# The first norm's last scalings and the first up unit's eviction and taps change places

### Which function is being tuned?

```python
def trunk_layer(x, ..., p):                       # called for each of 2 layers
    mix, ... = token_mix(x, ...)                  # ends with merged @ w_o
    x1 = layer_norm(ALPHA * x + mix, p['ln1_g'], p['ln1_b'])
    ff, conv_buf = conv_ffn(x1, ...)
    return layer_norm(ALPHA * x1 + ff, p['ln2_g'], p['ln2_b']), ...

def layer_norm(x, g, b):                          # over 1024 channels
    return (x - mean) * rsqrt(var + LN_EPS) * g + b

def conv_ffn(x, past, w_up, conv_w, conv_b, w_down):
    h = x @ w_up                                  # 1024 -> 2 * 2816
    y = conv_b + h[t-2] * conv_w[0] + h[t-1] * conv_w[1] + h[t] * conv_w[2]
    val, gate = y[..., :D_FF], y[..., D_FF:]
    return (gelu(gate) * val) @ w_down
```

### Which lines change?

On ScalarE `finish(3, 1)` moves from ahead of the up loop into `after_act(0)`, behind the eviction of unit A0. On VectorE the six operations `scale(3, 2)` to `scale(3, 7)` move from ahead of the up loop into `after_dve(0)`, behind the four taps of A0. Nothing is added or left out, and no wait is changed.

```diff
@@ act_norm
                 take_mean(4)
                 finish(3, 0)
                 rsqrt(4)
-                finish(3, 1)
 
                 def after(n_u):
                     if n_u == 0:
-                        finish(3, 2)
-                        finish(3, 3)
+                        for q in range(1, 4):
+                            finish(3, q)
                     if n_u == 2:
                         for q in range(4):
                             finish(4, q)
@@ dve_norm
                 scale(3, 0)
                 scale(3, 1)
                 variance(4)
-                for k in range(2, 8):
-                    scale(3, k)
 
                 def after(n_u):
+                    if n_u == 0:
+                        for k in range(2, 8):
+                            scale(3, k)
                     if n_u == 1:
                         for k in range(8):
                             scale(4, k)
```

### What does the profiler show before the change?

The page is one execution under the profiler, slowest core; times in us unless marked ns, Lnnn a source line. Parts: engine busy times, 40 slices in busy tenths (PEclk is TensorE's granted clock), DMA queues, the critical chain, the costliest instruction groups (busy, mean ns, idle before and its releaser), DMA issues.

```text
span 2138.2 us, 35990 instructions; the slowest of 8 cores (2123.4 to 2138.2 us)
## 1 busy us (share of the span) xinstructions
PE 1992.3 (93%) x12127; PEld 993.8 (46%) x12320; DVE 1540.7 (72%) x2064; ACT 1069.6 (50%) x1943; POOL 175.2 (8%) x230
## 2 busy tenths in 40 slices
PE   5899899999899999999978989999997999999996
PEld 2554344444444444444535544444443444444444
DVE  7767467745989899945767865444479899987457
ACT  3644332225866666613355453232377676665224
POOL 4001100000300000000120010000012000000000
PEclk9787899999999999999988989999998999999998
DMA  9326364313343531124282261721222444221142
GB/s 167 77 40 133 77 117 73 84 40 109 138 75 65 83 55 34 25 61 127 101 188 55 63 167 23 149 43 41 83 95 101 84 85 69 40 46 63 41 147 90
DMA packets 112352, 179.26 MB, mean 84 GB/s; under 512 B 45326, under 2 KB 76782, under 8 KB 109068
## 3 DMA queue, kind: packets, MB, share of 16 engines
q0 software_dynamic: 20768, 70.46, 20.5%
q1 hardware_dynamic: 91404, 106.48, 16.1%
HBM read 195.11 MB, written 52.71 MB: 116 GB/s over the span
## 4 chain that ended last, share of the span: by engine, by line
PE 68%; DVE 17%; issue 7%; ACT 4%; DMA 3%; POOL 1%; DVEq 0%; SPq 0%; ACTq 0%; another core or an unknown queue 0%; POOLq 0%
PE ps L2125 24%; PE ps L1443 14%; PE ps L2245 10%; PE ps L1456 6%; PE ps L2228 4%; PE ps L531 2%; PE ps L2118 2%; DVE y L2213 1%; DVE gbf L161 1%; PE ps L487 1%; DMA park<-piece 1%; PE ps L518 1%; DVE xh L1734 1%; PE ps L1617 1%; PE ps L548 1%
## 5 line engine op out<-in xcount | busy, mean ns | idle before, releaser
L2125 PE MATMUL ps<-xb,wup 128*128 128x512 bf16 x2750 | 615.2, 382 | 24.1 <-DVE y L2213 20.3
L2125 PEld LDWEIGHTS ps<-xb,wup 128*128 128x128 bf16 x2816 | 274.1, 98 | 349.3 <-issue 39.8
L2213 DVE SCALAR_TENSOR_TENSOR y<-ps,spm,y 128x1023 f32<-128x1023 f32 (+1 forms) x352 | 429.0, 1275 | 5.0 <-ACT y L2173 3.0
L2245 PE MATMUL ps<-gb,wdn 128*128 128x512 bf16 (+1 forms) x1734 | 323.8, 347 | 1.4
L1469 ACT ACTIVATE th<-ps,halfb 128x512 f32<-128x512 f32 (+1 forms) x240 | 149.1, 623 | 348.2 <-PE ps L1443 334.7
L1443 PE MATMUL ps<-xb,wm 128*128 128x512 bf16 (+1 forms) x1416 | 290.3, 347 | 1.3
L2245 PEld LDWEIGHTS ps<-gb,wdn 128*128 128x128 bf16 x1760 | 157.6, 98 | 166.6
L2173 ACT ACTIVATE y<-ps,spm 128x1024 f32<-128x1024 f32 x176 | 210.4, 1214 | 0.0
L1481 DVE SCALAR_TENSOR_TENSOR mA<-th,ps 128x512 f32<-128x512 f32 (+1 forms) x160 | 97.3, 608 | 137.0 <-PE ps L1456 129.5
L1443 PEld LDWEIGHTS ps<-xb,wm 128*128 128x128 bf16 x1440 | 130.3, 98 | 136.0
L2189 DVE TENSOR_TENSOR gb<-y,y 128x1024 bf16<-128x1024 f32 x88 | 107.8, 1225 | 54.5 <-ACT y L2145 49.9
(11 more groups left out here) (386 smaller groups left out, 2578.7 us busy)
## 6 DMA issues: line engine op xcount, KB each, us to landing
wup<-w_up POOLq DMA_DIRECT2D x44, 512.0 KB, 6.4
wm<-w_m POOLq DMA_DIRECT2D x12, 1088.0 KB, 10.5
res<-xh SPq DMA_DIRECT2D x24, 512.0 KB, 2.7
wdn<-w_dn POOLq DMA_DIRECT2D x22, 512.0 KB, 9.2
xy<-res SPq DMA_DIRECT2D x20, 512.0 KB, 8.5
dz<-zst SPq DMA_DIRECT2D x16, 512.0 KB, 4.7
zf<-dz SPq DMA_DIRECT2D x16, 512.0 KB, 6.1
res<-xy SPq DMA_DIRECT2D x16, 512.0 KB, 2.7
```

The lines of the kernel that those rows point to most:

```text
L2125: x = pe.matmul(slot(nn)[:, 512 * hf:512 * hf + 512], w[:, k, j, :], xb[:, k, c0:c0 + 512], start=k == 0, stop=k == KC - 1)
L2213: tok[j] = V.ok(dve.scalar_tensor_tensor(y, slot(use + j)[:, 0:1024 - sh], taps(ch)[2 - sh], y, ALU.mult, ALU.add), tap_done if sh == 2 el ...
L2245: x = pe.matmul(pb, wdn[:, k, dc * 128:(dc + 1) * 128], gb[:, phys(k), c0:c0 + n], start=k == 0, stop=k == NPAIR - 1)
```

### How long did it take before?

| quantity | value |
|---|---|
| median of 3 runs | 2133.95 us (lowest 2132.45) |
| profiled execution, its own time | 2139.75 us |
| its span on the slowest core | 2138.2 us |
| PE busy | 1992.3 us, 93% |
| VectorE (DVE) busy | 1540.7 us, 72% |
| ScalarE (ACT) busy | 1069.6 us, 50% |
| chain that ended last | PE 68%, DVE 17%, issue 7%, ACT 4%, DMA 3% |
| up products (L2125), PE idle just before them | 24.1 us, of it 20.3 us ended by the taps (L2213) |

### What happened to the run time?

Slower: a run takes 0.57% more time than it did.

The changed kernel took 2151.56 us (median of 6 runs, 2144.25 to 2155.41) beside 2137.88 us for the kernel before (median of its 6 runs). In some executions of either kernel the cores of one die run at a lower granted clock and the time is some per cent longer; the ratios leave these out, the medians do not. The ratio to the kernel before is 1.0057, 95% interval 1.0035 to 1.0079: slower by about half a per cent. On a later occasion, in one session with the kernel before, it took 2145.83 us against 2134.65 us, ratio 1.0051, interval 1.0038 to 1.0065.

The account below looks back on a forecast made before the run. The prediction took VectorE, not TensorE, as the limit at the hand-over. Two new idle gaps delay A1's taps by 5.1 us a layer; twice 5.1 us on 2134 gave 2144 us, range 2134 to 2150.

Parts of the forecast that it names:

- A0's taps, put ahead of the six scalings, start after 2.1 us of idle time: VectorE at the hand-over: free at 575.4 us, idles 2.1 us, then does A0's four taps from 577.5 to 582.4.
- ScalarE evicts A1 only behind its last finish: ScalarE after the six scalings: last finish until 592.9 us, A1's first half evicted at 594.1; VectorE idles another 2.8 us.
- TensorE's gain ahead of A2 would be given back ahead of B0: TensorE at the up units: A2's wait falls from 7.1 to some 0.4 us, but it idles over 9 us at B0.
- the shift passes through undiminished: From A1's taps onward: the 5 us delay reaches TensorE undiminished and stays, since nothing later catches up.
- The strongest case against: Behind A1's taps: slack absorbs the shift, 6.7 us from A2's wait remain in each layer; about 2121 us.
- the last step: Whole kernel: twice 5.1 us on 2134 gives 2144 us, slower by 0.5%.
- A clock explanation: Experiments' rival at B0: TensorE's longer wait and lower clock behind it cause the loss; ratio stays 1.004 or more.

### Why the prediction had the mechanism and the sign right, and the time outside its range

The main cause: the change makes VectorE, which sets the pace at the start of the up units, stand idle twice in each layer, 2.1 us ahead of the taps of the first unit (A0) and 2.9 us ahead of those of the second (A1). This delay of 5.1 to 5.2 us reaches TensorE whole, though TensorE's wait ahead of the third unit (A2) gets shorter, as the wait ahead of the fourth (B0) grows: the first down product starts 10.3 us later over the two layers. The kernel is slower by 0.5% (ratio 1.0051, interval 1.0038 to 1.0065, in the second comparison; 1.0057, 1.0035 to 1.0079, in the first).

- That A0's taps, put ahead of the six scalings, start after 2.1 us of idle time held: 2.07 us, ended by ScalarE's eviction. With two scalings put back into this gap, the first down product came 3.1 us a layer earlier than in the changed kernel.
- That ScalarE evicts A1 only behind its last finish, which now waits for the sixth scaling, held too: 2.86 us of idle time on VectorE. With A1 evicted ahead of the finishes the loss fell by 3.0 us a layer. With both edits together it was gone (ratio 0.9996, interval 0.9986 to 1.0006). The Trainium skill, "PSUM — Partial Sum Buffer", section "Engine vs sequencer instructions", calls the queues of ScalarE, VectorE and GpSimd strict FIFO; the trace agrees, since A1's products were done at 581.99 us and the eviction stood behind the finishes until 595.5.
- That TensorE's gain ahead of A2 would be given back ahead of B0 held: A2's wait, 7.1 us before, was to fall to 0.4 us, and B0 was to wait over 9 us. In 13 of 16 cases (eight cores, two layers) the waits were 0.15 to 0.75 us and 9.5 us; in the other 3, the slowest core's first layer among them, 2.06 and 7.84 us. In those 3 TensorE had reached the end of A1 sooner; B0 began 22.8 us behind the last variance operation of tile 4 there too (22.8 to 23.0 us in all 16), because it is A1's taps that release it.
- That the shift passes through undiminished held: 5.11 us at A1's taps, at A3 and at the first down product. The strongest case against, in which slack behind A1's taps absorbs it and A2's earlier start remains as a gain (2121 us), is refuted by this shift, and by the kernel with both gaps filled: A2 waits only 1.33 us there, and nothing is gained.
- What failed is the last step, "Twice 5.1 us on 2134 is 2144 us", with a range that ended at 2150, against a measured median of 2151.56 us. The loss that it adds was right: 10.3 us against 10.2. What it put at nothing, without a reason, is how far the slowest core, which makes the time, can stand above the others. In the six runs of the first comparison the slowest core stood 8.0 us above the middle of the eight in the mean; in the second set of the changed kernel it was 4.0 us, and in the kernel before beside it 4.1 us. The middle core took 2139.8 and 2140.4 us in the two sets. In the longest run, of 2155.41 us, two cores took 2153.9 and 2152.5 us at mean granted clocks of 0.957 and 0.956, and the other six 2135.2 to 2141.5 us at 0.968 to 0.974. So these 4 us came with the set of runs and not with the change, and 2145.83 us in the second set shows that the same sum could as well have landed within 2 us. Why single cores had the lower clock stays open, and so does about 1 us by which the middle core lost more (11.2 to 11.5 us) than the 10.3 to 10.4 us found between the marks.

A clock explanation was tested as well. After the 7.84 us wait TensorE took 9.05 us for B0 instead of 7.07: the granted clock was 0.50 (the level of 1.2 GHz) in the first 1.4 us and 1.00 (2.4 GHz) in the last 4.7 us. The Trainium skill, "TensorE: Matmul & The Clock Gate", Part 1, says that throttled is the default state and that activity releases it; the trace agrees. But the lower clock is not the cause of the loss: with A1 evicted ahead of the finishes B0 still took 9.03 us and most of the loss was gone, and with both gaps filled it took 9.83 us in one layer with no loss at all. On the slowest core of each of these two kernels and of the changed one, TensorE waits for taps again a little behind B0, 2.9 us ahead of the second product of the next such unit (B1), so time gained on B0 would only lengthen that wait.

### What carries over to other kernels?

When TensorE waits for a chain of other engines, rate a reordering by the chain's idle time and not by the wait that it shortens: here a wait cut from 7.1 to 2 us or less bought nothing, because the next slot came later. Work moved behind another engine's step needs that step ready in time, and the queue of each helper has to be followed past the first unit, to the next item that stands behind the moved work. A forecast of half a per cent for the slowest of eight cores needs a range that also covers how far that core stands above the middle: 4.0 us in one set of runs here and 8.0 in another. To see an effect of this size, compare the middle cores, or the distance between two marks, too.

### What was unexpected of the hardware?

- A fixed piece of work on VectorE changes with what GpSimd does at its side: a scaling of 128x1024 elements took 1.21 to 1.23 us alone and 1.87 or 2.06 us with a cast running. Moving the casts by reordering ScalarE alone cost 0.6 us a layer, and in the kernel with two scalings ahead of A0's taps, four scalings that met no cast ended the stretch 0.9 us sooner than expected. The Trainium skill, "SBUF — State Buffer", section "SBUF: two separate sides", describes a port pair shared by the two engines that whoever starts first holds for its whole instruction; the trace agrees, as with ScalarE's order alone changed the scaling that started at 574.71 us, 0.27 us after a cast of 1.07 us, ended 1.07 us after the cast did.
- With both gaps filled, the same wait of 3.27 us ahead of B0 was followed once by a stretch at a mean granted clock of 0.71 (9.83 us for 32 products) and once by full speed (7.07 us), on one core in one run.
- The clock can fall after the work has resumed. In the kernel before, TensorE waited 2.34 us ahead of B1's second product; the granted clock was 1.00 during the wait, 0.98 in the first 1.3 us of work behind it and 0.50 in the next 1.2 us, and 16 products took 5.30 us instead of 3.61.
